# A hybrid layer's three stages laid into one unrolled sequence beside the weight stream

## The diff under test

The even layer becomes one sequence, unrolled over the 56 tiles of its input projection (224 units, 112 half tiles). Tiles come in another order: queries first, then keys and values by turns, then the four tiles of one recurrent head after another, into one buffer that each head reuses. At fixed places of the sequence every engine has a piece of other work ahead of its part of a unit: rotations, the attention of one head in four stages, two key pages a unit from unit 36 on, the selection, and from unit 114 to 214 the value pages; each recurrent head's gates and core run in eight stages while the tiles of the next arrive. Key pages are turned by TensorE, copied by ScalarE, and scored by TensorE into rows (a partition for each sample and head), on which the selection then works. The recurrent heads use two chunks of 128 tokens in the place of four of 64, with products of 32 by 32 blocks. The mixers' output goes through a buffer of its own, from which the high and low parts are made at the end; x is loaded again for the residual.

```diff
+def even_row(n):
+    if n < HEADS:
+        return Z_QB + n
+    if n < N_ATT:
+        return (Z_KB, Z_VB)[n % 2] + (n - HEADS) // 2
+    return Z_HGRN[(n - N_ATT) % 4] + (n - N_ATT) // 4
...
+def rope_at(q):
+    if q % 2 and 3 <= q < 2 * HEADS + 3:
+        return (q - 3) // 2
+    if q % 4 == 3 and 2 * HEADS + 3 <= q < PERIOD0 + 1:
+        return HEADS + (q - 2 * HEADS - 3) // 4
+    return None
+def attention_at(q):
+    r = q - (2 * HEADS + 5)
+    return divmod(r, 4) if 0 <= r < 4 * HEADS else None
+def gates_at(q):
+    r = q - PERIOD0
+    return divmod(r, 8) if 0 <= r < 8 * HEADS + 8 else None
+def keys_at(u):
+    r = 2 * (u - 2 * KEY_Q0)
+    return range(max(0, r), min(N_PAGES, r + 2)) if r >= 0 else range(0)
+def values_at(u):
+    def upto(w):
+        return min(N_PAGES, max(0, (w - VALUE_U0) * N_PAGES // (VALUE_U1 - VALUE_U0)))
+    return range(upto(u), upto(u + 1))
...
+            def even_unit(n, k):
+                if k == 0 and n >= 2:
+                    pe.wait_ge(tile_free, n - 1)
+                pe.wait_ge(lo_done, 4 * n + k + 1)
+                for c in range(4):
+                    kt, s, bank = 4 * k + c, 4 * (n % 2) + k, st[n % 2][:, 0:TOK]
+                    hi, lo = whi[:, s, c * P:(c + 1) * P], wlo[:, s, c * P:(c + 1) * P]
+                    if n == 0:
+                        pe.wait_ge(first_lo, kt + 1)
+                    mm(bank, hi, hA[0][:, kt, :], start=(kt == 0), stop=False)
+                    mm(bank, hi, hA[1][:, kt, :], start=False, stop=False)
+                    ins = mm(bank, lo, hA[0][:, kt, :], start=False, stop=(kt == MT - 1))
+                ins.then_inc(unit_used, 1)
...
+            def key_turn(idx):
+                pe.wait_ge(page_landed[idx % 4], 16 * (idx // 4 + 1))
                 for half in range(2):
+                    if idx:
+                        pe.wait_ge(kt_saved, 2 * (idx - 1) + half + 1)
+                    for h in range(4):
+                        ins = tr(m[half][:, h * P:(h + 1) * P], ring[:, idx % 4, (4 * half + h) * P:(4 * half + h + 1) * P], ident[:, :])
+                    ins.then_inc(kt_turned, 1)
+            def key_score(idx):
+                grp, b, gi = key_page(idx)
+                pe.wait_ge(kt_saved, 2 * idx + 2)
+                if idx == 0:
+                    pe.wait_ge(qz_ready, 1)
+                if idx % 32 == 0 and grp:
+                    pe.wait_ge(s_saved, 2 * grp)
+                for r in range(2):
                     for j in range(4):
+                        ins = mm(m[2][32 * j:32 * j + 32, gi * P:(gi + 1) * P], qz[:, b, r, j, :], KT[:, idx % 2, j + 4 * r, :],
+                                 start=(idx % 32 == 0 and r == 0), stop=(idx % 32 == 31 and r == 1), tile_position=(0, 32 * j),
+                                 skip_group_check=True)
+                ins.then_inc(k_scored, 1)
...
+            def value_page(v):
+                g, b = divmod(v, DEC)
+                p = N_PAGES + v
+                if b == 0 and g < PAGES - 1:
+                    turn_weights(g + 1)
+                pe.wait_ge(page_landed[p % 4], 16 * (p // 4 + 1))
+                pe.wait_ge(pz_saved, g + 1)
+                if v == 0:
+                    pe.wait_ge(s_saved, BLOCKS)
+                for j in range(4):
+                    c = (4 * b + j) * 32
+                    ins = mm(m[2][32 * j:32 * j + 32, 0:2 * P], PZ[:, g % 2, c:c + 32],
+                             ring[:, p % 4, :].rearrange("p (r j e) -> p r j e", r=2, j=4)[:, :, j, :],
+                             start=(v == 0), stop=(v == N_PAGES - 1), tile_position=(0, 32 * j), skip_group_check=True)
+                ins.then_inc(v_used, 1)
...
+            def core(h, stage):
+                if stage == 1:
+                    pe.wait_ge(CV.sem, CV.at("q6", h))
+                    if h:
+                        pe.wait_ge(CA.sem, CA.at("o", h - 1))
+                        pe.wait_ge(CV.sem, CV.at("sn7", h - 1))
+                    else:
+                        pe.wait_ge(AA.sem, AA.before(HEADS))
+                        pe.wait_ge(AV.sem, AV.before(HEADS))
+                    for c in range(2):
+                        for l in range(LEVELS):
+                            for r in range(4):
+                                s = slice(c * P + 32 * r, c * P + 32 * r + 32)
+                                k_, q_ = (W[:, l, s], W[:, l, s]) if l < LEVELS - 1 else (ka[:, s], zg[:, 3, s])
+                                n = (c * LEVELS + l) * 32
+                                ins = mm(m[3][32 * r:32 * r + 32, n:n + 32], k_, q_, start=True, stop=True, tile_position=(0, 32 * r),
+                                         skip_group_check=True)
+                    ins.then_inc(CP.sem, CP.one("levels"))
...
+                    pe.wait_ge(CV.sem, CV.at("va", h))
+                    if h == 0:
+                        pe.wait_ge(kt_saved, 2 * N_PAGES)
+                    else:
+                        pe.wait_ge(CA.sem, CA.at("s1", h - 1))
+                    for c in range(2):
+                        tr(m[1][:, c * P:(c + 1) * P], va[:, c * P:(c + 1) * P], ident[:, :])
+                    for c in range(2):
+                        ins = tr(m[1][:, (2 + c) * P:(3 + c) * P], W[:, LEVELS + 1, c * P:(c + 1) * P], ident[:, :])
+                    ins.then_inc(CP.sem, CP.one("turned"))
+                    tr(m[4][0:8, 192:192 + P], ka[:, SEQ:TOK], ident[:, :])
+                    tr(m[4][0:8, 192 + P:192 + 2 * P], va[:, SEQ:TOK], ident[:, :]).then_inc(CP.sem, CP.one("t8"))
+                elif stage == 2:
+                    pe.wait_ge(CA.sem, CA.at("rows", h))
+                    for c in range(2):
+                        ins = mm(m[1][:, c * P:(c + 1) * P], hvk[:, 2 + c, :], hvk[:, c, :], start=True, stop=True, skip_group_check=True)
+                    ins.then_inc(CP.sem, CP.one("U"))
+                    pe.wait_ge(CV.sem, CV.at("vm", h))
+                    mm(m[5][:, :], kv8[:, 0:P], vm8[:, 0:4, :], start=True, stop=True).then_inc(CP.sem, CP.one("kv_a"))
+                    pe.wait_ge(CA.sem, CA.at("l6", h))
+                    mm(m[4][:, :], kv8[:, 0:P], vm8[:, 4:8, :], start=True, stop=True).then_inc(CP.sem, CP.one("kv_b"))
+                elif stage == 3:
+                    pe.wait_ge(CA.sem, CA.at("s1", h))
+                    pe.wait_ge(CV.sem, CV.at("sn7", h))
+                    for c in range(2):
+                        mm(m[3][:, c * P:(c + 1) * P], hvk[:, c, :], Aatt[:, c, :, :].rearrange("p r t -> p (r t)"), start=(c == 0), stop=False,
+                           skip_group_check=True)
+                    mm(m[3][:, P:SEQ], Sst[:, 0, :], qd[:, :], start=False, stop=False, skip_group_check=True)
+                    for b in range(DEC):
+                        ins = mm(m[3][:, SEQ + b:SEQ + b + 1], S0[:, b, :], zg[:, 3, SEQ + b:SEQ + b + 1], start=False, stop=(b == DEC - 1),
+                                 skip_group_check=True)
+                    ins.then_inc(CP.sem, CP.one("o"))
+                elif stage == 4:
+                    pe.wait_ge(CA.sem, CA.at("square", h))
+                    mm(m[5][:, 0:TOK], ones[:, :], sqo[:, :], start=True, stop=True).then_inc(CP.sem, CP.one("ssum"))
...
+            def even_pieces(q):
+                t, a, g = rope_at(q), attention_at(q), gates_at(q)
+                if t is not None:
+                    rope(t)
+                if a:
+                    attention(*a)
+                if q == SELECT_Q0:
+                    own_scores()
+                if q == SELECT_Q0 + 4:
+                    turn_weights(0)
+                if g and g[0]:
+                    core(g[0] - 1, g[1])
+            def even_pages(u):
+                for idx in keys_at(u):
+                    key_turn(idx)
+                    if idx:
+                        key_score(idx - 1)
+                    if idx == N_PAGES - 1:
+                        key_score(idx)
+                for v in values_at(u):
+                    value_page(v)
...
+            for n in range(ZE):
+                for k in range(4):
+                    if k % 2 == 0:
+                        even_pieces(2 * n + k // 2)
+                    even_pages(4 * n + k)
+                    even_unit(n, k)
...
+            def hi_unit(n, k):
+                if k % 2 == 0:
+                    act.wait_ge(raw_landed[2 * (n % 2) + k // 2], 16 * (n // 2 + 1))
+                if n >= 2:
+                    act.wait_ge(unit_used, 4 * n + k + 1 - SLOTS)
+                s = 4 * (n % 2) + k
+                A(whi[:, s, :], raw[:, s, :], ACT.Copy).then_inc(hi_done, 1)
...
+            def key_save(idx):
+                if idx >= 2:
+                    act.wait_ge(k_scored, idx - 1)
+                for half in range(2):
+                    act.wait_ge(kt_turned, 2 * idx + half + 1)
+                    A(KT[:, idx % 2, 4 * half:4 * half + 4, :], m[half][:, :].rearrange("p (h t) -> p h t", h=4), ACT.Copy)\
```

(165 more changed lines are left out.)

1137 lines of the change are left out of this document (485 added, 652 removed).

## The computation

```python
z = h @ w_in                                   # 2048 -> 7168
qa, fa, ia, ga, qb, kb, vb = split(z)          # 8 heads of 128 each
logf = logaddexp(log(lb), log1p(-lb) + log_sigmoid(fa))
ka, va = -expm1(logf), silu(ia)
oa, S = gla_scan(qa, ka, va, logf, s0)         # gated linear recurrence with a state per head
oa = head_rms_norm(oa, gn) * sigmoid(ga)
qb, kb = rope(qb), rope(kb)
ob = attn(qb, kb, vb)
y = concatenate([oa, ob]) @ w_out
...
# attn of a sample token: 2048 past keys in 16 pages of 128, found through a page table
gate = einsum('bthd,bjhd->bthj', q, mean of each block of 256 keys)
idx = top_k(gate, 3)
p = softmax(scores of the 3 blocks chosen and of the own key)
ob = p @ (values of the 3 blocks) + p_own * v
```

## Baseline

| what | value |
| --- | --- |
| median of three runs (lowest, highest) | 3168.26 us (3160.73, 3173.21) |
| span of the profiled execution | 3168.7 us |
| TensorE matmul / weight load | 2880.0 us (91%) / 2687.5 us (85%) |
| VectorE / ScalarE / GpSimd | 2161.4 us (68%) / 1500.1 us (47%) / 144.8 us (5%) |
| mean granted TensorE clock | 0.934 of full speed |
| read and written | 597.50 MB and 28.73 MB, 198 GB/s over the span |
| chain that ended last, by engine | TensorE 73%, VectorE 16%, issue 4%, DMA 3%, ScalarE 2% |

### Its profile

One profiled execution on the slowest core, in us unless ns is written; L12 is line 12 of the kernel. 1 busy time (PEld: TensorE's weight loads), 2 busy tenths in 40 slices (PEclk: granted clock), 3 DMA queues, 4 the chain that ended last, 5 costly groups with the idle time before them and its releaser, 6 DMA issues.

```text
span 3168.7 us, 70413 instructions
## 1 busy us (share of the span) xinstructions
PE 2880.0 (91%) x22723; PEld 2687.5 (85%) x22723; DVE 2161.4 (68%) x5865; ACT 1500.1 (47%) x2828; POOL 144.8 (5%) x277
## 2 busy tenths in 40 slices
PE   7888883677789999999999999999699999999997
PEld 7788872334489999999999988898599999999997
DVE  4799978766666777756756665666466677757656
ACT  4333322333256765544545444554356755545544
POOL 0111101222100000000000000000000000000000
PEclk9899986666799999999999999999799999999999
DMA  6598854676655555555555656655455565655654
GB/s 218 205 323 310 310 206 144 224 244 236 230 174 171 178 184 183 181 180 181 182 181 171 203 200 212 219 192 198 149 179 172 179 185 180 184 179 180 190 168 138
DMA packets 181550, 627.56 MB, mean 198 GB/s; under 512 B 19536, under 2 KB 40416, under 8 KB 177104
## 3 DMA queue, kind: packets, MB, share of 16 engines
q1 hardware_dynamic: 135056, 449.74, 44.5%
q0 software_dynamic: 37920, 138.97, 12.9%
q10 hardware_dynamic: 8480, 37.59, 3.3%
HBM read 597.50 MB, written 28.73 MB: 198 GB/s over the span
## 4 chain that ended last, share of the span: by engine, by line
PE 73%; DVE 16%; issue 4%; DMA 3%; ACT 2%; DVEq 1%; ACTq 0%; POOLq 0%; POOL 0%; SPq 0%
PE stream L465 22%; PE stream L466 21%; PE stream L467 21%; DVE kring L1261 5%; DVE wlo L1138 4%; DMA vring<-in_cache_v 2%; PE stream L532 1%; PE mix L564 1%; PE mix L592 1%; DVE Sb L1261 1%; PE mix L674 1%; DVE ze L1179 1%; DMA raw<-in_w_even_in 1%; ACT whi L812 0%; PE mix L681 0%
## 5 line engine op out<-in xcount | busy, mean ns | idle before, releaser
L1138 DVE TENSOR_TENSOR wlo<-raw,whi 128x512 fp32r<-128x512 f32 (+1 forms) x1696 | 1099.6, 680 | 550.0 <-ACT whi L812 538.4
L812 ACT ACTIVATE whi<-raw 128x512 fp32r<-128x512 f32 (+1 forms) x1696 | 1014.6, 620 | 952.3 <-PE stream L467 825.3
L465 PE MATMUL stream<-hA_hi,whi 128*128 128x264 f32 x2688 | 787.9, 293 | 77.1 <-DVE ze L1179 40.0
L465 PE MATMUL stream<-hB_hi,whi 128*128 128x264 f32 x2816 | 800.9, 284 | 3.8 <-DVE ab L1199 3.8
L466 PE MATMUL stream<-hB_lo,whi 128*128 128x264 f32 x2816 | 799.2, 284 | 0.0
L467 PE MATMUL stream<-hB_hi,wlo 128*128 128x264 f32 x2816 | 798.7, 284 | 0.0
L466 PE MATMUL stream<-hA_lo,whi 128*128 128x264 f32 x2688 | 775.0, 288 | 0.0
L467 PE MATMUL stream<-hA_hi,wlo 128*128 128x264 f32 x2688 | 773.8, 288 | 0.0
L465 PEld LDWEIGHTS stream<-hA_hi,whi 128*128 128x128 f32 x2688 | 519.5, 193 | 104.6 <-DVE wlo L1138 58.9
L465 PEld LDWEIGHTS stream<-hB_hi,whi 128*128 128x128 f32 x2816 | 531.7, 189 | 4.3 <-DVE wlo L1138 4.2
L466 PEld LDWEIGHTS stream<-hB_lo,whi 128*128 128x128 f32 x2816 | 532.1, 189 | 0.1
(11 more groups left out here) (320 smaller groups left out, 2715.5 us busy)
## 6 DMA issues: line engine op xcount, KB each, us to landing
raw<-in_w_f_in SPq DMA_DIRECT2D x352, 512.0 KB, 3.7
kring<-in_cache_k POOLq DMA_DIRECT2D x128, 512.0 KB, 5.2
vring<-in_cache_v POOLq DMA_DIRECT2D x128, 512.0 KB, 5.0
raw<-in_w_f_o SPq DMA_DIRECT2D x128, 512.0 KB, 3.6
raw<-in_w_odd_in SPq DMA_DIRECT2D x128, 512.0 KB, 3.8
raw<-in_w_even_in SPq DMA_DIRECT2D x112, 512.0 KB, 6.0
raw<-in_w_f_o SPq DMA_DIRECT2D x64, 384.0 KB, 3.5
raw<-in_w_even_out SPq DMA_DIRECT2D x32, 512.0 KB, 4.1
```

The source lines that it names most:

```text
L465: mm(bank, hi, p.src[0][:, kt, :], start=first, stop=False)
L812: A(whi[:, 4 * j + k, 0:n], raw[:, 4 * j + k, 0:n], ACT.Copy).then_inc(hi_done, 1)
L1138: v.tensor_tensor(wlo[:, 4 * j + k, 0:n], raw[:, 4 * j + k, 0:n], whi[:, 4 * j + k, 0:n].bitcast(F32), ALU.subtract).then_inc(lo_done, 1)
```

## A guess before measuring

TensorE bounds most of the span, but not the even layer before the change; there its terms sum to about 730 us plus 50 to 70, output projection near 790 instead of 881, so 3,075 us, range 2,985 to 3,135.

## Measured

Faster: a run takes 1.5% less time than it did.

The changed kernel takes 3119.85 us (median of four runs, 3111.58 to 3121.49) against 3166.11 us: a ratio of 0.9846 with an interval of 0.9832 to 0.986 (the two medians alone give 0.9854), so 46 us faster where 91 were forecast. The time lies inside the forecast range. The gain is clear of the noise, but counted by a threshold of 2% the outcome is "the same", which the forecast gave a chance of 0.05.

What follows compares the result with a forecast made beforehand.

Steps and rivals of the forecast that it cites:

- The forecast's mechanism: Even layer: attention, selection, recurrent heads and value pages go under the weight stream, whose matmuls fill their waits; gain about 90 us.
- relief for VectorE: Projection with key scoring: the change takes the key products off VectorE, 849 of them taking 183.8 us.
- The stream of the input projection's 2,688 matmuls: Even layer on TensorE: 2,688 stream matmuls at 96 us for 797 cost 324 us.
- allowance for start, tail and stalls: Even layer on TensorE: 50 to 70 us more for the start, the last head's tail and stalls.
- Pages and heads: Even layer on TensorE: key pages about 220 us, value pages 70, recurrent and attention heads with the rotations 115.
- Transfers: Even layer: pages and weights, 193 MB at 303 GB/s, need 637 us, so transfers don't bind earlier.
- The other side: Even layer: lock step at every half tile drops TensorE to 0.69, page work grows 130 us, time 3,210; slower 0.10.

## Looking back

### Why the forecast had the direction and only half of the gain

**What made it faster.** The forecast's mechanism held: attention, selection, recurrent heads and value pages ran by themselves before, with TensorE busy for 33 of 100 us and then at 0.69 of its clock for 310 us. Now they lie under the weight stream, TensorE is busy for 285 and 280 us of two stretches of 300 at 0.96 to 0.97 of its clock, and the output projection starts at 838 us and not at 881: these 43 us are nearly the whole gain of 46. This is read from the windows; no run laid the stages beside each other with the key scores left on VectorE, or with the recurrent heads' chunks left at 64 tokens.

**What gave much of it back: the key scores' new engine.** In the old kernel, products on VectorE cut to an eighth of their columns made the whole 61 us faster (ratio 0.981), so the scores cost it at least 61 us, and probably little more, since TensorE was then busy for 286 of 300 us of the projection. In the new kernel the same pages take 201 us of TensorE's time, 127 for turning (transposing) them and 74 for scoring, and TensorE is the engine that sets the end there. That this time is mostly paid and not hidden was measured for the turning: with 42 us of it left out the new kernel gained 22, with 70 left out it gained 58, and most of the rest went into longer waits, above all for ScalarE's copies of the turned pages (15 and 10 us more). An estimate from these figures, not measured by itself: at the same rates, for the scores too, the 201 us cost the new kernel some 105 to 165 us, against some 61 on VectorE before, so the move gave back some 45 to 105 us of what laying the stages beside each other won. This isn't why the forecast missed: it had 220 us for these pages in its sum. But it never set them against what the old place of the scores cost, and told of the move as relief for VectorE.

**The step that failed: the size of two terms.** The forecast added up TensorE's work in the even layer and put the output projection's start at 790 us; it came at 838. The stream of the input projection's 2,688 matmuls was put at 324 us, the rate of an undisturbed stretch (797 matmuls in 96 us), and it measured 370. The allowance for start, tail and stalls was 50 to 70 us, and that became 98. Pages and heads came out 36 us cheaper than forecast, which hid part of the miss: without this luck the time would have been some 3,156 us, outside the stated range.

- The stream. 179 of its matmuls come first behind other work and took 0.23 us in the median, 179 come last ahead of other work and took 0.18 in the mean, the others 0.12. By their sums that is some 32 us over 0.12 us each, and the rest of the 46, some 14 us, is the matmuls between them, which average 0.127 with the spells at half clock in them. The price is one of changing between products on the full array and products on 32 columns of it, not one of each new start: with the stream parted into four pieces a weight unit and no more such changes the kernel took 3104.95 us, no slower than the changed kernel, and its stream, turning and scores summed to 569 us, against 566 with the exponentials moved (below), which gave the key stage the same clock without the parting. With the changes between the two shapes in the key stage (120 to 420 us) doubled on top, and the scores halved to do it, it took 34 us more. The forecast charged each piece of work at its own rate and no change between them.
- The stalls. Once in each of the eight prompt heads ScalarE had that head's exponentials in line ahead of a key page's copy, and TensorE stood for 2.2 us; behind six of the eight waits it worked for some 3.4 us at half clock. With the exponentials put behind the copies, and nothing else changed, the kernel took 3094.24 us, 26 us less, and the key stage ran 299.65 of 300 us at full clock. In the value stage (480 to 780 us) TensorE waited 19 us for pages; with half of each page's bytes the kernel took 3093.97 us, also 26 us less. Each gain is known to some 7 us; by the medians each was worth more than the waits that the trace lists, 18 and 19 us.

**Transfers.** The forecast had them not binding, by 637 us of transfers at 303 GB/s against 790. This held for the key stage, where with half of each page transferred TensorE did the same work in the same 300 us at 145 GB/s as at 242. It failed in part for the value stage, where transfers ran at 317 GB/s and kept their engines 0.90 busy: a mean over the whole layer doesn't show what a stage asks for.

**The other side.** The forecast's way to a slower kernel, lock step between the engines until TensorE falls to 0.69 of its clock, didn't come: the clock stayed at 0.96 to 0.97 in the key and value stages and at 0.91 in the 60 us between them, and fell to 0.76 only in the last 58 us ahead of the output projection, where the last head has no stream beside it.

### What to carry to other kernels

Before work is moved off a busy engine, find what it costs where it is, by making it light there and timing the kernel: here 263 us of VectorE's time in one stretch (183.8 of products, 79.3 of their sums) cost the kernel at least 61 (that much was won with an eighth of the columns left), and the engine that takes it over may be the one that sets the end. When pieces of other work are laid into a stream, charge each change of shape beside the pieces, and look for the engine that has something long in line ahead of a short copy that the busiest engine needs; reordering that one queue won 26 us, more than half of the change's 46. And read transfers by stage, not over the layer.

### What the runs showed of the hardware

- A change between full-array products and 32-column products costs each neighbouring stream matmul about 0.1 us: 0.21 us ahead and 0.23 us behind, where 0.12 is usual; ahead of transposes on the full array the stream's last one stays at 0.12. Transposes pay it too: the last of eight takes 0.20 us ahead of a score, the others 0.11. The Trainium skill, TensorEngine Tiling (Array Packing), Key Properties, says that changing the tiling mode drains TensorE; these rows are in line with that, and here the change costs about 0.1 us.
- Two products on one 32-column strip took as long as eight on four strips, two on each (0.56 and 0.57 us to the next row's start); four, one on each strip, took 0.35. So here the time of such a group went by the products on its longest strip. The Trainium skill, TensorEngine Tiling (Array Packing), says under Key Properties that tiles work independently; these rows agree.
- A wait of TensorE of 2.2 us was followed by some 3.4 us at half clock in six of eight cases, with TensorE busy on both sides of it; with such waits gone, the granted clock of 120 to 420 us went from 0.97 to 1.00.
- Eight transposes of a float32 key page took 0.96 to 1.02 us between scores or behind the stream, ahead of a score, and 0.79 between stream blocks, with 0.21 for the stream matmul behind them, at a granted clock of 1.00.
